# Sample attention: probabilities times values on four column groups, folded by the product that turns the result

### Which function is being tuned?

```python
def dilated_sample_group(q, k_new, v_new, k_buf, v_buf, dil, steps, win):
    ...
    s = jnp.einsum('bthd,btjhd->bthj', q, ks).astype(jnp.float32) * (dh ** -0.5)
    p, lse = masked_softmax(s, valid[None, :, None, :])
    o = jnp.einsum('bthj,btjhd->bthd', p.astype(vs.dtype), vs)
    ...

def sparse_attend(q, ks, vs, valid):
    ...
    s = jnp.einsum('bqgrd,bqkgd->bqgrk', qg, ks).astype(jnp.float32) * (dh ** -0.5)
    p, _ = masked_softmax(s, valid[:, :, None, None, :])
    o = jnp.einsum('bqgrk,bqkgd->bqgrd', p.astype(vs.dtype), vs)
    return o.reshape(bsz, nq, nh * dh)

def reference(...):
    for l in range(DEPTH):
        xs = swiglu_half(xs, ffn1_norm[l], ffn1_wg[l], ffn1_wu[l], ffn1_wd[l])
        hs = rmsnorm(xs, mix_norm[l])
        ...
        for g, (win, dil) in enumerate(A_GROUPS):
            o, lse, kb, vb = dilated_sample_group(...)
        a_out = combine_dilated(outs, lses, xs.dtype)
        b_out = bb * short_conv(u_hist, conv_w[l], t_len)
        c_out = dsa_sample(q, k_new, v_new, qi, ki_new, wi, cache_c_kv[l], ...)   # ends in sparse_attend
        xs = merge_branches(xs, hs, a_out, b_out, c_out, ...)
        xs = swiglu_half(xs, ffn2_norm[l], ffn2_wg[l], ffn2_wu[l], ffn2_wd[l])
```

### What was edited?

In A, key tile n goes to column group n mod 4 (result partitions from 32 (n mod 4)), so four partial sums of 32 rows stand one below another; ScalarE copies all 128 rows instead of 32, and the two transposes become two products with a constant that adds the four parts while it turns them. In C the operands change places: the probabilities become the weights, 32 columns per key head, and the head's 64 columns of values move; tile n and head g go to group 2 (n mod 2) + g. ScalarE now copies this result too, and two products add its two parts and turn it, before VectorE copies it out. ScalarE's part of a job therefore ends with a wait for the product in C as well. Two constants are added, and a table of gains shares memory with the result of A.

```diff
--- before.py
+++ after.py
@@ -74,7 +74,7 @@
 
 
 NCF = _columns(CF, ("ident", 128), ("cos", 192), ("sin", 192), ("spread", 128), ("pair", 4),
-               ("rowsel", 256), ("causal", 512), ("newkeys", 64))
+               ("rowsel", 256), ("causal", 512), ("newkeys", 64), ("fold", 64), ("stack", 32))
 NCB = _columns(CB, ("ident", 128), ("hide", 128), ("dilated", 2 * 3 * 256), ("cached", A_TILES * P),
                ("window", 3 * 120), ("rows", NB * 64))
 
@@ -169,7 +169,7 @@
         cb = sb("cb", NCB, BF16)
         ones = sb("ones", P)
         rot = sb("rot", 2 * 192)
-        gains = sb("gains", 4 * P)
+        gains = aT[:, 0:4 * P]
         vec = sb("vec", 36)
         eps = sb("eps", 1)
         rs = sb("rs", T)
@@ -219,7 +219,8 @@
         cbuf_at = (2 * KEYS, 2 * KEYS + NPAGES * 256, 0)
         branch_at = 2 * KEYS + 2 * NPAGES * 256
         branch = area[:, branch_at:branch_at + KD * T].rearrange("p (k t) -> p k t", k=KD)
-        arows = pT[0:32, 768:1024]
+        arows = pT[:, 768:1024]
+        crows = silu[:, 0:64]
         term = [pT[:, 0:T], pT[:, T:2 * T]]
         kip = [kbuf[:, 0:2048], vbuf[:, 0:2048]]
         own_at = sum(wide[:3])
@@ -326,8 +327,8 @@
         sj_turned = count("sj_turned", SAMPLE_JOBS)
         sj_pT = count("sj_pT", SAMPLE_JOBS)
         sj_out = count("sj_out", SAMPLE_JOBS, 1)
-        sj_rows = count("sj_rows", NB)
-        sj_back = count("sj_back", NB)
+        sj_rows = count("sj_rows", SAMPLE_JOBS)
+        sj_back = count("sj_back", SAMPLE_JOBS)
         sj_done = count("sj_done", SAMPLE_JOBS, 1)
         m_ready = count("m_ready", 48)
         m_taken = count("m_taken", 48)
@@ -882,17 +883,27 @@
                             pe.wait_ge(av_in.sem, av_in.at(l, 48) + b * 48)
                             for n in range(nt):
                                 v = vbuf3[:, n, :] if n < A_TILES else va3[:, 2, (n - A_TILES) * 256:(n - A_TILES + 1) * 256]
-                                last = mm(bank(3, 256, 32), pT[:, n * 32:(n + 1) * 32], v, start=(n == 0), stop=(n == nt - 1))
+                                at = 32 * (n % 4)
+                                last = mm(ps[at:at + 32, 3 * 512:3 * 512 + 256], pT[:, n * 32:(n + 1) * 32], v,
+                                          start=(n < 4), stop=(n >= nt - 4))
                         else:
                             for n in range(nt):
                                 v = cpage(b % CBUFS, n, P) if n < NPAGES else vc3[:, 2, :]
-                                last = mm(bank(3, 64), v, pT[:, n * 64:(n + 1) * 64], start=(n == 0), stop=(n == nt - 1))
+                                for g in range(2):
+                                    at = 64 * (n % 2) + 32 * g
+                                    last = mm(ps[at:at + 32, 3 * 512:3 * 512 + 64], pT[:, n * 64 + g * 32:n * 64 + g * 32 + 32],
+                                              v[:, g * HD:(g + 1) * HD], start=(n < 2), stop=(n >= nt - 2))
                         last.then_inc(sj_out.sem, 1)
+                        pe.wait_ge(sj_rows.sem, sj_rows.at(l, j0 + 1) + b)
+                        fold = cst("fold")
                         if kind == "a":
-                            pe.wait_ge(sj_rows.sem, sj_rows.at(l, 1) + b)
                             for j in range(2):
-                                last = tr(bank(3, 32, at=256 + j * 32), arows[:, j * P:(j + 1) * P], ident[0:32, 0:32])
-                            last.then_inc(sj_back.sem, 1)
+                                last = mm(bank(3, 32, at=256 + j * 32), arows[:, j * P:(j + 1) * P], cst("stack"), start=True, stop=True)
+                        else:
+                            for g in range(2):
+                                last = mm(ps[64 * g:64 * g + 64, 3 * 512 + 256:3 * 512 + 288], crows, fold[:, g * 32:g * 32 + 32],
+                                          start=True, stop=True)
+                        last.then_inc(sj_back.sem, 1)
 
                     def two(i):
                         scores_of(i, 1)
@@ -1196,9 +1207,8 @@
                             keys(b + 1)
                         act.wait_ge(sj_turned.sem, sj_turned.at(l, j0 + 1) + b)
                         copy(pT[:, 0:wt], ps[:, 2048:2048 + wt]).then_inc(sj_pT.sem, 1)
-                        if kind == "a":
-                            act.wait_ge(sj_out.sem, sj_out.at(l, 1) + b)
-                            copy(arows, bank(3, 256, 32)).then_inc(sj_rows.sem, 1)
+                        act.wait_ge(sj_out.sem, sj_out.at(l, j0 + 1) + b)
+                        copy(*((arows, bank(3, 256)) if kind == "a" else (crows, bank(3, 64)))).then_inc(sj_rows.sem, 1)
 
                     keys(0)
                     for i in range(NB // 2 - 1):
@@ -1517,10 +1527,7 @@
                             queries(b + 2, e)
                         for r in range(rounds_each):
                             topk_round()
-                        if kind == "a":
-                            dve.wait_ge(sj_back.sem, sj_back.at(l, 1) + b)
-                        else:
-                            dve.wait_ge(sj_out.sem, sj_out.at(l, j0 + 1) + b)
+                        dve.wait_ge(sj_back.sem, sj_back.at(l, j0 + 1) + b)
                         for hp in range(2):
                             p0 = hp * 64
                             if kind == "a":
@@ -1530,7 +1537,7 @@
                                 src = ps[p0:p0 + 64, at:at + 96].rearrange("p (j q) -> p j q", j=2)[:, :, hp * NT:(hp + 1) * NT]
                             else:
                                 dst = cT3[p0:p0 + 64, :, bass.ds(tok, NT)]
-                                src = ps[p0:p0 + 64, 3 * 512 + hp * 32:3 * 512 + hp * 32 + 32].rearrange("p (r t) -> p r t", r=4)
+                                src = ps[p0:p0 + 64, 3 * 512 + 256:3 * 512 + 288].rearrange("p (r t) -> p r t", r=4)
                             last = cp(dst, src)
                         last.then_inc(sj_done.sem, 1)
 
@@ -1649,6 +1656,11 @@
     q, k = np.arange(NPROMPT)[:, None], np.arange(NPROMPT)[None, :]
     part(CF, f, "causal")[:] = np.where(k <= q, 0, MASKED).reshape(2, P, 256).transpose(1, 0, 2).reshape(P, 512)
     part(CF, f, "newkeys")[0:64] = np.where((seq[:, None] == seq[None, :]) & (at[None, :] <= at[:, None]), 0, MASKED)
+
+    fold = part(CF, f, "fold").reshape(P, 2, 32)
+    for r in range(P):
+        fold[r, r // 32 % 2, r % 32] = 1
+    part(CF, f, "stack")[:] = fold.sum(1)
 
     part(CB, b, "ident")[:] = np.eye(P)
     part(CB, b, "hide")[:] = np.eye(P) * HIDE
```

### What does the profiler show before the change?

One profiled execution on the slowest core, in us unless ns is written; L12 is line 12 of the kernel. 1 busy time (PEld: TensorE's weight loads), 2 busy tenths in 40 slices (PEclk: granted clock), 3 DMA queues, 4 the chain that ended last, 5 costly groups with the idle time before them and its releaser, 6 DMA issues.

```text
span 2694.2 us, 28099 instructions
## 1 busy us (share of the span) xinstructions
PE 2483.0 (92%) x10398; PEld 1651.1 (61%) x10398; DVE 989.8 (37%) x1748; ACT 485.2 (18%) x996; POOL 281.9 (10%) x532
## 2 busy tenths in 40 slices
PE   6989999998889899999998998999988898999998
PEld 3766567654447556677665664776544565576766
DVE  2001356755557441200010024667555654412000
ACT  1000221133321232100000003111333213311000
POOL 3420000000011220000342000000000202200000
PEclk9999999999999877999999999999999997889999
DMA  5484337373535341233537532573554443322342
GB/s 167 154 254 129 98 137 272 116 251 128 178 116 161 98 126 47 89 130 117 156 126 247 147 85 80 199 279 103 195 178 156 139 138 100 94 76 96 122 129 67
DMA packets 317939, 382.29 MB, mean 142 GB/s; under 512 B 23901, under 2 KB 300966, under 8 KB 316138
## 3 DMA queue, kind: packets, MB, share of 16 engines
q1 hardware_dynamic: 292290, 257.40, 30.8%
q0 software_dynamic: 19712, 118.79, 12.6%
q10 hardware_dynamic: 5800, 4.30, 0.5%
HBM read 374.80 MB, written 92.91 MB: 174 GB/s over the span
## 4 chain that ended last, share of the span: by engine, by line
PE 84%; DVE 6%; DMA 5%; ACT 2%; issue 2%; SPq 0%; DVEq 0%; ACTq 0%
PE ps L611 46%; PE ps L663 10%; PE ps L885 4%; PE ps L889 4%; PE ps L849 3%; PE ps L858 3%; PE ps L823 2%; PE ps L826 2%; PE ps L875 1%; PE ps L704 1%; PE ps L768 1%; DMA ring<-in_ffn_wu 1%; PE ps L714 1%; ACT pT L994 1%; DMA ring<-in_ffn_wd 1%
## 5 line engine op out<-in xcount | busy, mean ns | idle before, releaser
L611 PE MATMUL ps<-h,ring 128*128 128x320 f32 x3200 | 874.8, 436 | 33.9 <-DVE h L1279 17.4
L611 PEld LDWEIGHTS ps<-h,ring 128*128 128x128 f32 x3200 | 613.2, 192 | 292.3 <-issue 24.0
L611 PE MATMUL ps<-area,ring 128*128 128x320 f32 x1280 | 349.3, 436 | 14.8 <-DMA ring<-in_ffn_wd 7.4
L663 PE MATMUL ps<-ring,h 128*128 128x256 f32 (+3 forms) x1440 | 319.1, 381 | 9.7 <-DVE h L1279 7.0
L611 PEld LDWEIGHTS ps<-area,ring 128*128 128x128 f32 x1280 | 244.3, 191 | 119.8 <-DMA ring<-in_ffn_wd 7.9
L663 PEld LDWEIGHTS ps<-ring,h 128*128 128x128 f32 (+1 forms) x1440 | 242.4, 177 | 80.8 <-issue 21.1
L1287 DVE TENSOR_TENSOR area<-silu,ps 128x320 f32<-128x320 f32 x64 | 31.2, 487 | 536.1 <-ACT silu L1019 536.1
L370 POOL DMA_DIRECT2D area<-in_cache_c_idx x256 | 137.0, 535 | 463.3 <-issue 448.2
L386 POOL DMA_DIRECT2D area<-in_cache_c_kv x176 | 98.4, 559 | 724.0 <-issue 724.0
L994 ACT ACTIVATE kT<-ps 128x512 f32<-128x512 f32 (+3 forms) x248 | 126.0, 544 | 190.3 <-PE ps L826 117.8
L1394 DVE MAX8 best<-area 64x8 f32<-64x2112 f32 x64 | 150.4, 2349 | 1.0
(11 more groups left out here) (185 smaller groups left out, 1989.1 us busy)
## 6 DMA issues: line engine op xcount, KB each, us to landing
out_s_a_kv<-in_cache_a_kv POOLq DMA_DIRECT2D x64, 1020.0 KB, 9.3
ring<-in_w_in SPq DMA_DIRECT2D x80, 512.0 KB, 4.8
ring<-in_ffn_wg SPq DMA_DIRECT2D x64, 512.0 KB, 4.5
ring<-in_ffn_wu SPq DMA_DIRECT2D x64, 512.0 KB, 4.6
ring<-in_ffn_wd SPq DMA_DIRECT2D x64, 512.0 KB, 5.0
area<-in_cache_a_kv SPq DMA_DIRECT2D x32, 1024.0 KB, 6.3
ring<-in_w_gate SPq DMA_DIRECT2D x48, 512.0 KB, 4.7
area<-in_cache_c_kv POOLq DMA_DIRECT2D x176, 128.0 KB, 2.9
```

Of the source, the lines that this page charges most:

```text
L611: last = mm(bank(b, T), w[:, j, c0:c0 + P], rhs[:, j, :], start=(j == 0), stop=(j == k - 1))
L663: last = mm(dst, h3[:, k, t0:t0 + rows], w[:, k, :], start=(k == 0), stop=(k == KD - 1))
```

### How long did it take before?

| | |
|---|---|
| time, median of 3 runs | 2705.34 us (2701.98 to 2708.53) |
| the profiled execution: its own time, its span | 2695.87 us, 2694.2 us |
| busy: TensorE, VectorE, ScalarE, GpSimd | 2483.0, 989.8, 485.2, 281.9 us |
| TensorE on the values of A (L885): busy, share of the ending chain | 116.8 us, 4% |
| TensorE on the values of C (L889): busy, share of the ending chain | 92.1 us (without the tile of new keys), 4% |
| granted TensorE clock from 700 to 720 us (A), from 940 to 960 us (C) | 1.00, 0.76 |

### What was expected?

The prediction took TensorE to bound the kernel where the change acts. Windowed attention's 57 us saved less sparse attention's 5 us lost made 52 us, from 2705 to about 2653 us, range 2618 to 2705.

### Faster or slower?

New time over old: 0.9523, so faster.

The changed kernel took 2579.09 us (median of four runs, 2574.73 to 2581.3) against 2706.94 us beside it: a ratio of 0.9523, with a 95% interval of 0.9495 to 0.955. That is 127.9 us less, where 52 were forecast.

A forecast was written before the change was run, and what follows sets the result against it.

The forecast's parts named there:

- the direction: Whole kernel: faster, 2705 to about 2653 us; chance of faster 0.79, within 0.2% 0.08, slower 0.13.
- what bounds the stretch: Where the change acts: TensorE is the bound, transfers are not the last wait, and VectorE should fit in the shorter job.
- half the time in windowed attention: Windowed attention's product: only neighbouring tiles overlap, so half of 7.09 us goes, 3.5 us saved per job, 57 us in all.
- four truly parallel groups: Windowed attention: with all four column groups truly parallel, up to 78 us saved; no chance of its own given.
- 69 ns for each instruction of sparse attention: Sparse attention's product: an issue floor of 69 ns, so 68 instructions take 4.7 us, 1.5 us saved per job.
- a loss of 5 us: Sparse attention, 16 jobs: 1.5 us saved against about 1.8 us added, 0.3 us lost per job, 5 us in all.
- what the fold adds: Sparse attention: the trip to ScalarE and back and the late first copy of turned keys add about 1.8 us per job.
- The other side: Strongest way to a slower kernel: no gain in windowed attention, sparse attention 5 us more per job, about 2785 us; slower 0.13.
- The groups do not overlap at all: Windowed attention gains nothing; in the same case sparse attention's 68 instructions take 138 ns each, 9.4 us; slower 0.13.

### Why was the prediction wrong?

**The main cause of the outcome.** The four column groups of the array work fully side by side. The product of windowed attention fell from 7.09 to 1.93 us in nearly every job, at a granted clock of 1.00 before and after; that of sparse attention fell from 6.21 to 1.20 us in the job shown, where the clock rose too. There are sixteen jobs of each, on the path that sets the end. The stages of windowed attention shrank by 77.7 us and those of sparse attention by 52.9; the whole kernel became 127.9 us faster. With the sparse product kept in its new form but put on a single group, it took 3.99 us and its stages lost 50.4 of those 52.9 us. The Trainium skill, in "TensorEngine Tiling (Array Packing)", section Theoretical Speedup, gives up to 4x where a dimension is at most 32; the trace comes near it, with 7.09 / 1.93 = 3.7 in windowed attention.

**Right: the direction, and what bounds the stretch.** TensorE did set the pace of the sample jobs. The cache transfers and VectorE had room for the shorter job: a job of windowed attention went from 20.53 to 15.41 us, 5.12 us less, as much as the product itself gave (5.16 us).

**Wrong: half the time in windowed attention.** The prediction let only two tiles overlap, because each fp32 product is two instructions to the same group and strict order would hold up the next tile behind the second one. It forecast 3.5 us saved per job and 57 us in all; the product gave 5.16 us per job and the stages 77.7 us. (That four truly parallel groups would save up to 78 us it did say, without a working, and set aside.) The array does not keep that order. Four instructions start within about 20 ns, and a batch comes every 216 ns, the time of one instruction alone. A tile's second instruction waits for its group while those of other groups pass it. The limit of that was measured by giving each group its four tiles in a row: the product then took 4.59 us, with never more than two groups at work. The 7.09 us show no floor for what instructions to different groups may do; only one group was ever used in it.

**Wrong: 69 ns for each instruction of sparse attention.** The prediction read the pace of twelve instructions of the same shape, 0.83 us, as a floor of issue, and set 68 of them at 4.7 us. Those twelve all went to one column group, and most of their pace was the time that the group was held: on one group such instructions started every 56 ns. In the changed kernel the 68 take 1.20 us, 18 ns each; on one group, 3.99 us, 59 ns each. That term alone is 3.5 us a job, 56 us in all. It is the largest miss: a loss of 5 us was forecast for the sparse part, and it gained 52.9, while the windowed part was off by 21.

**Left out: the clock in sparse attention.** The prediction priced the old product at 6.2 us, measured where the granted clock was 0.62, and the new one from instructions at full clock. In the one job that the kernel before did at full clock, the old product took 4.01 us and the job 14.51, where the others took 17.3 to 19.1 (the last of a stage left out); one job of the kernel with the windowed half alone was the same, 4.01 and 14.51. So at full clock the exchanged operands save nothing in the product (3.99 us on one group), the four groups save 2.8 us, and with the fold a job goes from 14.51 to 13.6 or 13.7: 0.8 to 0.9 us saved, some 14 us over sixteen jobs. That the gain was 52.9 us is due to the low clock, in two ways. First, the old product loses more by it: wholly at the lower level it took 7.52 us and the new one 2.14, 5.4 us apart. A stage with the four groups took 130.2 us at a mean clock of 0.78, in the kernel that gave each group of windowed attention four tiles in a row, against 153.8 at 0.76 before. Second, the clock rose: over a whole stage it was 0.75 to 0.77 with the old product and 0.78 to 0.91 with the exchanged operands, on one group as on four. What raises it was not separated, and how much of the gain belongs to each of the two stays open.

**Right in mechanism and nearly in size: what the fold adds.** 1.8 us per job were forecast for the way through ScalarE and the late copy of turned keys; the trace has 0.57 us from the product to the next key turning, and 1.56 us of waiting at the first score product, 2.13 us. Of the waiting, 0.30 us was there before the change in the job at full clock, which leaves 1.83. The exchange of operands without parallel groups gained 2.5 us over both layers, so this cost is just about paid by the higher clock.

**The other side.** "The groups do not overlap at all" can be set aside by the batches of four. Even on one group the sparse product was 3.99 us at full clock and at most 6.44 us, in a job with a clock of 0.59, not 9.4.

### What carries over to other kernels?

A product with at most 32 result rows leaves three quarters of the array's columns idle; splitting its long sum over the four column groups made it 3.7 times as fast here. The price was small where the result was copied and turned anyway (a copy of 0.38 us in place of 0.37, and 0.27 us more until the next work on TensorE) and about 2 us a job where that trip was new. Give neighbouring products to different groups: the same tiles, four in a row to each group, gained only half as much in the product (4.59 against 1.93 us). A pace that is read from instructions of one group is the pace of that group, not of the issue; and the clock belongs in the sum: price the old and the new work at the same clock (4.01 us, not 6.21), and expect a product that loses more at the low clock to gain more when it goes.

### What did the runs show of the hardware that was not expected?

**Weight loads side by side.** Eight weight loads of about 0.11 us were in flight in one step of 0.12 us at the start of A's product, and loads went on while matmuls were in flight; the batches of four kept their 216 ns, so weights did not hold them up.

**Overtaking, within limits.** Instructions for one group passed waiting ones for another, three of them, as the starts of the product with four tiles in a row to each group show: its fifth instruction starts at 887 ns and the first of the next group at 893.

**A clock that differs where nothing was changed.** The prompt's attention, ahead of the windowed stage, has the same instructions in all these kernels. From 600 us to the start of the windowed stage the kernel before had a clock of 1.00 and took until 617.0 us. The next two rows are the kernel before and the changed kernel, which took until 622 us for the same 68 instructions:

```profile
600.00:617.00 17.00, 13.59 (x68) 7.39 (x66) 11.12 (x46) 6.58 (x28) 0.00 (x0) 1.00 0.01 1
...
600.00:622.00 22.00, 20.58 (x68) 11.01 (x68) 10.90 (x44) 6.82 (x28) 0.00 (x0) 0.57 0.01 4
```

The kernel with only the sparse attention changed was 20 instructions behind at 600 us and took until 629 us:

```profile
600.00:629.00 29.00, 28.09 (x88) 15.07 (x88) 13.92 (x56) 8.42 (x34) 0.49 (x1) 0.51 0.20 64
```

The same happened in layer 2: in the last 100 us before the windowed stage, roughly, the clock was 0.92 before, 0.84 after and 0.73 in that kernel. In the profiled executions the stretches before the windowed stages so took 13.2 us more after the change (5.5 and 7.7), 18.1 with the windowed half alone, and 37.1 with the sparse half alone. The two halves gained 57.5 and 14.8 us of span there, 45.6 less together than the 117.9 of the whole, and these stretches account for 42.0 of it. The profiled execution of the sparse half took 2681.34 us, though, and its median was 2660.0; how much of the 25 us between the medians lies in these stretches is not shown. What decides the clock in them from run to run was not tried and stays open.
